# Prompt attention: the order of logits, turned rows and index scores on TensorE

## The chip, the core and the metric

The kernel runs on one core of a Trainium2 chip. The metric is the device time of one execution in microseconds (us). The engines are TensorE (PE in the profile, with its weight loads as PEld), VectorE (DVE), ScalarE (ACT), GpSimd (POOL) and SyncE (SP, which only issues transfers here). Each takes its own instructions in the order in which the program writes them and waits for the others through semaphores.

## The reference

One decoder layer over 2048 prompt tokens and 8 short samples, in float32. The change is in the sparse attention of the prompt. For each block of 128 queries:

```python
dots  = einsum('bthd,bsd->bths', qi, ki_all) * D_IDX ** -0.5       # 4 index heads
score = einsum('bths,bth->bts', relu(dots), wi * H_I ** -0.5)       # then causal
_, sel = top_k(score, 256)                                          # 256 keys of each query
logits = q . k_sel * HD_A ** -0.5 + bias                            # 8 heads, 2 kv heads
p = softmax(where(valid, logits, -inf));  o = p . v_sel
```

The kernel does not gather: it finds each query's threshold by a search over the scores, makes a mask of it (0 or -1e30) and takes the attention over all keys up to the diagonal with that mask added.

## The kernel before

`build` runs seven phases, one after the other: input projection, RWKV and convolution, prompt attention, sample attention, output projection, FFN up, FFN down. The change touches only prompt attention (`attention_prompt`), which the trace shows from 1680 to 3140 us.

The 2048 prompt rows are 16 tiles of 128. Tile a has 128 (a + 1) keys. One loop, `slots()` (L2444), sets the order of work on every engine. It goes through i from -1 to 17 and, for each i, through eight head places h = 0 to 7. In slot (i, h) three tiles are under way at once:

- tile a = i - 2 is attended at head place h: its softmax rows are turned and multiplied with V (`attend`, L2611);
- tile i (and i - 1) is in the search for its threshold: each test counts over a row of scores, then sets the next candidate. VectorE takes tests 0 to 12 and 18 to 20, ScalarE tests 13 to 17 and 21 to 31 (`VECTOR_SHARE`, `SCALAR_SHARE`, `SCALAR_LATER`, L2451). Test 18 on VectorE starts from ScalarE's result of test 17 (L2788 waits for L2708);
- tile n = i + 1 is got ready. At h = 2 (`TURN`) TensorE turns its query, key and index rows (L2656 to L2662), with ScalarE's copies between. From h = 3 (`SCORE`) on, one chunk of up to 512 keys of its index scores is made in each slot, so 1 to 4 slots for n = 3 to 15. A chunk is two score pairs (`ap_kiT,ap_qiT`, L2599) in the same two PSUM banks, 4 and 5. The second pair can start only when ScalarE has taken the first through ReLU (L2753), and the next head's turned rows need the same two banks, so they wait for the second pair's ReLUs (`act(scores)`). A slot later VectorE weighs the chunk (L2910, L2913).

The logits of tile a (`logits`, L2601, `ap_kT,ap_qT`) are made ahead of their use, for a pair of heads at a time. `ahead(a, h)` says which pair: in slots h = 0, 1 pair 1 of tile a, in 2, 3 pair 2, in 4, 5 pair 3, in 6, 7 pair 0 of tile a + 1. The even slot makes the keys up to 1024 (half 0), the odd slot those above 1024 (half 1, empty for tiles 0 to 7). VectorE reads them from PSUM banks 0 to 3, adds mask and bias and keeps the maximum (`reduce`, L2836, instructions of L2857). At the end of every odd slot, behind the tests of that slot, ScalarE takes the exponentials of the next pair's first head (L2695), for which the next slot's `attend` waits. `attend` itself alternates groups of up to four turned 128x128 blocks (L2620), ScalarE's copy of them (L2724, `ap_PT`) and the products with V. ScalarE puts one test between two such copies where there are three groups or more, and the rest of the slot's tests behind the ReLUs.

So ScalarE's order in slot h is: copies of `attend(a, h)` (with tests between), copies of the turned rows (h = 2), the four ReLUs of the chunk, the rest of the tests, in odd slots the exponentials.

TensorE's order in slot h is: logits of this slot, at h = 0 the turned outputs of tile a - 1 (L2631, which wait for VectorE's L2778), `attend(a, h)`, at h = 2 the turned rows of tile n, from h = 3 on the scores of tile n.

A matmul in float32 is shown in the trace as two passes, so "x4" of logits or scores is two matmuls (two heads, or two index heads).

Of the kernel before, what the change touches and what calls it, by code (L numbers as in the profile page):

```python
# [2317 lines left out]
def attention_prompt(nc, ident, t):  # L2318
# [5 lines left out]
    with ExitStack() as ctx:  # L2324
# [3 lines left out]
        QT = SEQ // P  # L2328
        NH, D = 8, 64
# [88 lines left out]
        def ahead(a, h):  # L2418

            return (a, h // 2 + 1) if h // 2 + 1 < NH // 2 else (a + 1, 0)  # L2420

        def half_chunks(a, half):

            return [(c, at, n) for c, (at, n) in enumerate(logit_chunks(a)) if c // 2 == half]
# [9 lines left out]
        def logit_names(a, pair, half):  # L2434

            return [f"L{a}_{pair}_{c}_{x}" for c, _, _ in half_chunks(a, half) for x in range(2)]
# [51 lines left out]
        pe_n, act_n, vec_n = [], [], []  # L2488
        for i, h, a, n in slots():
            if a is not None:  # L2490
                if a == 0 and h == 0:
                    pe_n += logit_names(0, 0, 0)
                    vec_n += reduce_names(0, 0, 0)
                    act_n += ["E0_0"]
                a2, pair = ahead(a, h)
                if a2 < QT:
                    pe_n += logit_names(a2, pair, h % 2)
                if h == 0 and a:
                    pe_n += [f"oT{a - 1}"]
                pe_n += [f"{k}{a}_{h}_{g}" for k, g in pv_order(a)]  # L2500
                act_n += ([f"o{a - 1}"] if h == 0 and a else [])
                for g, some in enumerate(copies_between(a, scalar_tests(i, h))[0]):
                    act_n += [f"e{a}_{h}_{g}"] + ([f"E{a}_{h + 1}"] if g == 0 and h % 2 == 0 else []) + scalar_test_names(some)
                vec_n += vector_test_names(i, vector_tests(i, h)[:1])
                if h == 0 and a:
                    vec_n += [f"rc{a - 1}", f"on{a - 1}"]
                if a2 < QT:
                    vec_n += reduce_names(a2, pair, h % 2)
            if n is not None:
                if h == TURN:  # L2510
                    pe_n += [f"Tq{n}", f"Tk{n}"]
                    vec_n += [f"{k}{n}" for k in ("r", "nq", "nk", "ni", "gq", "gi", "wi")]
                act_n += {0: [f"sq{n}"], 1: [f"std{n}"], TURN: [f"q{n}", f"k{n}"]}.get(h, [])
                if h == 1:
                    vec_n += [f"ss{n}"]
                c = scored(n, h, SCORE)
                if c is not None:
                    pe_n += [f"S{n}_{c}_{hp}" for hp in range(2)]
                    act_n += [f"R{n}_{c}_{x}" for x in range(4)]
                c = scored(n, h, WEIGH)  # L2520
                if c is not None:
                    vec_n += [f"A{n}_{c}_{x}" for x in range(4)]
                if h == NH - 1:
                    vec_n += [f"M{n}"]
            vec_n += vector_test_names(i, vector_tests(i, h)[1 if a is not None else 0:])
            act_n += scalar_test_names(copies_between(a, scalar_tests(i, h))[1] if a is not None else scalar_tests(i, h))
            if a is not None and h % 2 and ahead(a, h)[0] < QT:
                act_n += [f"E{ahead(a, h)[0]}_{2 * ahead(a, h)[1]}"]
            if 2 <= i - 1 < QT:
                vec_n += {NH - 4: [f"{k}{i - 1}" for k in CLOSE], NH - 3: [f"{k}{i - 1}" for k in PICK]}.get(h, [])  # L2530
            elif h == NH - 3 and 0 <= i - 1 < QT:
                vec_n += [f"mk{i - 1}"]
# [60 lines left out]
        @block.tensor  # L2593
        def _(pe):
            vec = lambda name: pe.wait_ge(*vec_s.at(name, 0))
            act = lambda name: pe.wait_ge(*act_s.at(name, 0))

            def mul(out, lhsT, rhs, start=True, stop=True):
                return pe.matmul(out, lhsT, rhs, start=start, stop=stop, skip_group_check=True)  # L2599

            def logits(a, pair, half):  # L2601
                for c, at, n in half_chunks(a, half):
                    for x in range(2):
                        before = l_ring[f"L{a}_{pair}_{c}_{x}"][1]
                        if before:
                            vec(read(before))
                    for x in range(2):
                        name, r = f"L{a}_{pair}_{c}_{x}", slice(64 * x, 64 * x + 64)
                        mul(pb[l_ring[name][0]][:, 0:n], qT[r, a % 4, pair, :], kT[r, at:at + n]).then_inc(*pe_s.step(name))

            def attend(a, h):  # L2611
                for kind, g in pv_order(a):
                    name = f"{kind}{a}_{h}_{g}"
                    if kind == "P":
                        b, before = p_ring[name]
                        if before:
                            act("e" + before[1:])
                        act(f"E{a}_{h}")
                        for x, k in enumerate(groups(a)[g]):
                            mm = pe.transpose(pb[4 + b][:, x * P:(x + 1) * P], lg[:, h, k * P:(k + 1) * P], ident)  # L2620
                    else:
                        b, _ = p_ring[f"P{a}_{h}_{g}"]
                        act(f"e{a}_{h}_{g}")
                        for x, k in enumerate(groups(a)[g]):
                            mm = mul(pb[6][:, HEADS[h] * D:(HEADS[h] + 1) * D], PT[:, b, x * P:(x + 1) * P], V[:, k, 64 * (h % 2):64 * (h % 2) + 64], k == 0, k == a)
                    mm.then_inc(*pe_s.step(name))

            def turn_outputs(a):
                vec(f"on{a}")
                for b in range(4):  # L2630
                    mm = pe.transpose(pb[7][:, b * P:(b + 1) * P], o_sb[:, 2 * b:2 * b + 2, :].rearrange("p h d -> p (h d)"), ident)  # L2631
                mm.then_inc(*pe_s.step(f"oT{a}"))

            pe.wait_ge(v_ld, 16)
            scores = None
            for i, h, a, n in slots():
                if a is not None:
                    if a == 0 and h == 0:
                        logits(0, 0, 0)

                    a2, pair = ahead(a, h)
                    if a2 < QT:
                        logits(a2, pair, h % 2)
                    if h == 0 and a:
                        turn_outputs(a - 1)
                    if scores:
                        act(scores)
                    attend(a, h)
                if n is not None and h == TURN:
                    vec(f"gi{n}")  # L2650
                    if a:
                        act(f"o{a - 1}")
                    if n:
                        act(f"k{n - 1}")
                    for b in range(4):
                        mm = pe.transpose(pb[7][:, b * P:(b + 1) * P], qkn[:, n % 2, b, :], ident)  # L2656
                    mm.then_inc(*pe_s.step(f"Tq{n}"))
                    act(f"q{n}")
                    for b in range(2):
                        pe.transpose(pb[7][:, b * P:(b + 1) * P], z[:, n % 2, 768 + b * P:768 + (b + 1) * P], ident)  # L2660
                    pe.transpose(pb[7][:, 2 * P:3 * P], qkn[:, n % 2, 4, :], ident)
                    pe.transpose(pb[7][:, 3 * P:4 * P], kin[:, n % 2, :, :].rearrange("p a d -> p (a d)"), ident).then_inc(*pe_s.step(f"Tk{n}"))  # L2662
                    act(f"k{n}")
                c = scored(n, h, SCORE)
                if c is not None:
                    at, m = chunks(keys(n))[c]
                    scores = f"R{n}_{c}_3"
                    for hp in range(2):

                        if c or hp:  # L2670
                            act(f"R{n}_{c if hp else c - 1}_{1 if hp else 3}")
                        elif n:
                            act(f"R{n - 1}_{len(chunks(keys(n - 1))) - 1}_3")
                        for o in range(2):
                            mm = mul(pb[4 + o][:, 0:m], qiT[64 * o:64 * o + 64, hp, :], kiT[64 * o:64 * o + 64, at:at + m])
                        mm.then_inc(*pe_s.step(f"S{n}_{c}_{hp}"))
            turn_outputs(QT - 1)
# [925 lines left out]
```

## Time and profile before

| | us |
|---|---|
| median of 3 runs | 5892.16 |
| lowest and highest | 5880.57, 5895.83 |
| the profiled execution, its own time | 5878.52 |
| its span in the trace | 5876.9 |
| prompt attention in it (1680 to 3140) | 1460 |
| TensorE busy over the whole span | 4806.7 (82%) |
| VectorE, ScalarE busy over the whole span | 2559.8 (44%), 1922.0 (33%) |

The 82% for TensorE is a mean over phases with different limits. In the 40 slices of the page it stands at 9 tenths in the FFN phases at the end and at 4 to 8 tenths in prompt attention (slices 12 to 21), where the granted clock of TensorE is at 5 to 8 tenths. Only the trace of that phase says what a change in it does.

### The profile page before, as it was taken

The page shows a single profiled execution, that of the slowest core. Times are in us where ns is not written, and L with a number is a line of the kernel's source. Part 1 is how long each engine was busy: PE and PEld are TensorE (multiplying, and loading weights), DVE is VectorE, ACT ScalarE, POOL GpSimd, SP SyncE. Part 2 cuts the span into 40 slices and gives each one's busy share as a digit, 9 for nine tenths or more (in the row PEclk, how much of TensorE's full clock was granted, in tenths as well). Part 3 has the DMA queues.
Part 4 walks back from the last instruction along what each step waited for, and adds up shares of the span by engine and source line. Part 5 has one row for each costly group of instructions (what it writes and reads, how often), then busy time and mean ns, then how long its engine had stood idle before and what let it go on. Part 6 is the DMA issues. An engine that isn't in the chain of part 4 may idle for free. (4 is left out here: it accounts for less than half of the span.)

```text
span 5876.9 us, 68429 instructions
## 1 busy us (share of the span) xinstructions
PE 4806.7 (82%) x25599; PEld 3724.2 (63%) x25599; DVE 2559.8 (44%) x5248; ACT 1922.0 (33%) x3231; POOL 300.7 (5%) x463
## 2 busy tenths in 40 slices
PE   7999499997635667777776368879999999899999
PEld 5666388886513345455554135668888888788877
DVE  2111267775557767778851653323222222212133
ACT  2110133333236656656664522222111111101043
POOL 0000300000000000000001000010000000000000
PEclk9999599998755555566788678889999999999999
DMA  3110400000020000000003012452111111434321
GB/s 137 57 45 35 51 13 15 13 12 8 6 76 15 12 11 9 11 7 5 3 4 107 0 72 115 149 158 67 44 44 44 44 44 44 159 117 153 107 71 59
DMA packets 316770, 315.20 MB, mean 54 GB/s; under 512 B 144955, under 2 KB 266266, under 8 KB 310170
## 3 DMA queue, kind: packets, MB, share of 16 engines
q1 hardware_dynamic: 286713, 175.80, 11.3%
q0 software_dynamic: 29856, 136.76, 6.4%
q8 instruction: 123, 2.02, 0.2%
q14 instruction: 78, 0.63, 0.0%
HBM read 211.29 MB, written 102.33 MB: 53 GB/s over the span
## 5 line engine op out<-in xcount | busy, mean ns | idle before, releaser
L728 PE MATMUL fu_ps<-fu_h_hi,fu_w_lo 128*128 128x512 f32 (+1 forms) x1760 | 652.5, 371 | 34.0 <-DVE fu_h_lo L785 31.0
L729 PE MATMUL fu_ps<-fu_h_lo,fu_w_hi 128*128 128x512 f32 (+1 forms) x1760 | 651.1, 370 | 0.0
L730 PE MATMUL fu_ps<-fu_h_hi,fu_w_hi 128*128 128x512 f32 (+1 forms) x1760 | 650.0, 370 | 0.0
L2599 PE MATMUL ap_ps<-ap_V,ap_PT 128*128 128x64 f32 x2176 | 408.7, 352 | 218.2 <-ACT ap_PT L2724 217.8
L2599 PEld LDWEIGHTS ap_ps<-ap_V,ap_PT 128*128 128x128 f32 x2176 | 375.4, 261 | 271.8 <-ACT ap_PT L2724 271.8
L968 PE MATMUL fd_ps<-fd_w_lo,fd_a_hi 128*128 128x512 f32 (+1 forms) x1088 | 427.8, 393 | 21.0 <-DVE fd_w_lo L1099 18.1
L970 PE MATMUL fd_ps<-fd_w_hi,fd_a_hi 128*128 128x512 f32 (+1 forms) x1088 | 425.9, 391 | 0.0
L969 PE MATMUL fd_ps<-fd_w_hi,fd_a_lo 128*128 128x512 f32 (+1 forms) x1088 | 425.9, 391 | 0.0
L728 PEld LDWEIGHTS fu_ps<-fu_h_hi,fu_w_lo 128*128 128x128 f32 x1760 | 335.4, 191 | 93.2 <-issue 35.3
L729 PEld LDWEIGHTS fu_ps<-fu_h_lo,fu_w_hi 128*128 128x128 f32 x1760 | 335.5, 191 | 56.3
L730 PEld LDWEIGHTS fu_ps<-fu_h_hi,fu_w_hi 128*128 128x128 f32 x1760 | 335.1, 190 | 56.8
L2620 PE MATMUL ap_ps<-ident,ap_lg 128*128 128x128 f32 x1088 | 221.9, 351 | 126.3 <-ACT ap_lg L2695 111.7
L2808 DVE TENSOR_SCALAR_CACHE_REDUCE ap_seen<-ap_sc,ap_srch 128x384 bf16<-128x384 f32 (+13 forms) x210 | 310.1, 1477 | 5.3
L2620 PEld LDWEIGHTS ap_ps<-ident,ap_lg 128*128 128x128 f32 x1088 | 172.7, 190 | 212.7 <-ACT ap_lg L2695 156.1
L2702 ACT ACTIVATE ap_sgn<-ap_sc,ap_srch 128x384 bf16<-128x384 f32 (+13 forms) x224 | 292.4, 1305 | 2.9
L761 ACT ACTIVATE fu_gpre<-fu_ps 128x512 f32<-128x512 f32 x88 | 52.5, 599 | 718.6 <-PE fu_ps L730 718.6
L307 PE MATMUL pi_psz<-pi_w_rows,pi_hT 128*128 128x512 f32 (+3 forms) x816 | 264.9, 485 | 0.0
L799 DVE TENSOR_SCALAR fu_gate<-fu_gpre,fu_cw 128x2048 f32<-128x2048 f32 x22 | 29.6, 1347 | 535.1 <-ACT fu_gprs L761 486.3
L1442 PE MATMUL rw_ps<-cv_up,cv_diag 128*128 (+1 forms) x1984 | 245.8, 275 | 0.0
L968 PEld LDWEIGHTS fd_ps<-fd_w_lo,fd_a_hi 128*128 128x128 f32 (+1 forms) x1088 | 202.5, 186 | 67.7 <-issue 18.2
L2599 PE MATMUL ap_ps<-ap_kT,ap_qT 64*128 64x512 f32 (+3 forms) x640 | 226.7, 840 | 10.8 <-ACT ap_kiT L2743 4.1
L1442 PEld LDWEIGHTS rw_ps<-cv_up,cv_diag 128*128 128x128 f32 x1984 | 234.7, 192 | 0.9
(533 smaller groups left out, 8464.8 us busy)
## 6 DMA issues: line engine op xcount, KB each, us to landing
fd_x<-x SPq DMA_DIRECT2D x48, 512.0 KB, 4.7
aT<-fu_gate POOLq DMA_DIRECT2D x22, 1056.0 KB, 8.0
fu_w_raw<-in_ffn_up SPq DMA_DIRECT2D x44, 512.0 KB, 5.1
fd_a<-aT SPq DMA_DIRECT2D x32, 704.0 KB, 4.8
x<-fd_x POOLq DMA_DIRECT2D x32, 512.0 KB, 3.0
zT<-pi_zc POOLq DMA_DIRECT2D x44, 256.0 KB, 2.3
fd_w_raw<-in_ffn_down SPq DMA_DIRECT2D x10, 1024.0 KB, 12.5
za<-pi_za POOLq DMA_DIRECT2D x16, 546.0 KB, 3.1
```

The lines of the kernel that those rows point to most:

```text
L307: mm = pe.matmul(psz[0:n, bank[name], 0:m], hT[:, k, cols(t)], w_rows[:, k, at:at + m], start=(k == 0), stop=(k == KD - 1))
L728: pe.matmul(out, wl, hh, start=(k == 0), stop=False)
L729: pe.matmul(out, wh, hl, start=False, stop=False)
L730: mm = pe.matmul(out, wh, hh, start=False, stop=(k == KD - 1))
L968: pe.matmul(out, a_hi[:, s, k, 0:n], w_lo[:, k, cols], start=first, stop=False)
L969: pe.matmul(out, a_lo[:, s, k, 0:n], w_hi[:, k, cols], start=False, stop=False)
L970: return pe.matmul(out, a_hi[:, s, k, 0:n], w_hi[:, k, cols], start=False, stop=last)
L1442: return pe.matmul(out, lhsT, rhs, start=start, stop=stop, skip_group_check=True)
L2599: return pe.matmul(out, lhsT, rhs, start=start, stop=stop, skip_group_check=True)
L2620: mm = pe.transpose(pb[4 + b][:, x * P:(x + 1) * P], lg[:, h, k * P:(k + 1) * P], ident)
L2702: act.activation(sgn[:, 0:keys(g)], sc[:, g % 3, 0:keys(g)], ACT.Sign, bias=state[:, NCAND:NCAND + 1], accum_out=s2[:, 0:1]).then_inc(*act ...
L2808: dve.tensor_scalar(seen[:, 0:keys(i)], row, col(CAND), 0.0, ALU.is_ge, ALU.add, accum_out=got).then_inc(*vec_s.step(f"t{i}_{r}"))
```

## The change

On TensorE alone, the logits that slot h + 1 needs are made at the end of slot h's `attend`, and no longer at the start of slot h + 1. `after(a, h)` names them. What stands between those two places is the rest of slot h: the turned rows of tile n at h = 2 and its scores at h = 3 to 6. The logits now stand in front of both. No instruction is added, removed or resized, and the order on VectorE, ScalarE, GpSimd and SyncE is the same; PSUM banks are the same too.

```diff
+        def after(a, h):
+            return ahead(a, h + 1) if h + 1 < NH else ahead(a + 1, 0)
...
                 a2, pair = ahead(a, h)
-                if a2 < QT:
+                if a == 0 and h == 0:
                     pe_n += logit_names(a2, pair, h % 2)
...
+                a2, pair = after(a, h)
+                if a2 < QT:
+                    pe_n += logit_names(a2, pair, 1 - h % 2)
...
                     a2, pair = ahead(a, h)
-                    if a2 < QT:
+                    if a == 0 and h == 0:
                         logits(a2, pair, h % 2)
                     if h == 0 and a:
                         turn_outputs(a - 1)
                     if scores:
                         act(scores)
                     attend(a, h)
+                    a2, pair = after(a, h)
+                    if a2 < QT:
+                        logits(a2, pair, 1 - h % 2)
                 if n is not None and h == TURN:
```

`pe_n` is the list that numbers TensorE's steps for the semaphore; the second part is the code that issues them. In slots without turned rows or scores (h = 0, 1, 7, and all slots of tiles 13 to 15) the two places are the same and nothing moves.

TensorE in tile a = 11 (n = 14), from the end of `attend` in slot 2 to the scores of slot 3. `ap_kT,ap_qT` are logits, `ap_kiT,ap_qiT` scores, `ap_qkn`, `ap_z`, `ap_kin` the rows to be turned. Before:

```order
L2599 MATMUL ap_ps<-ap_V,ap_PT 128x64 x8
L2656 MATMUL ap_ps<-ident,ap_qkn 128x128 x4
L2660 MATMUL ap_ps<-ident,ap_z 128x128 x2
L2661 MATMUL ap_ps<-ident,ap_qkn 128x128
L2662 MATMUL ap_ps<-ident,ap_kin 128x128
L2599 MATMUL ap_ps<-ap_kT,ap_qT 128x512 x2
L2620 MATMUL ap_ps<-ident,ap_lg 128x128 x8
L2599 MATMUL ap_ps<-ap_V,ap_PT 128x64 x4
L2620 MATMUL ap_ps<-ident,ap_lg 128x128 x4
L2599 MATMUL ap_ps<-ap_V,ap_PT 128x64 x8
L2599 MATMUL ap_ps<-ap_kiT,ap_qiT 128x512 x4
L2599 MATMUL ap_ps<-ap_kT,ap_qT 128x512 x4
```

The same stretch now (line numbers of the changed kernel: L2606 for logits, scores and V, L2627 for the turned blocks):

```order
L2606 MATMUL ap_ps<-ap_V,ap_PT 128x64 x8
L2606 MATMUL ap_ps<-ap_kT,ap_qT 128x512 x2
L2666 MATMUL ap_ps<-ident,ap_qkn 128x128 x4
L2670 MATMUL ap_ps<-ident,ap_z 128x128 x2
L2671 MATMUL ap_ps<-ident,ap_qkn 128x128
L2672 MATMUL ap_ps<-ident,ap_kin 128x128
L2627 MATMUL ap_ps<-ident,ap_lg 128x128 x8
L2606 MATMUL ap_ps<-ap_V,ap_PT 128x64 x4
L2627 MATMUL ap_ps<-ident,ap_lg 128x128 x4
L2606 MATMUL ap_ps<-ap_V,ap_PT 128x64 x8
L2606 MATMUL ap_ps<-ap_kT,ap_qT 128x512 x4
L2606 MATMUL ap_ps<-ap_kiT,ap_qiT 128x512 x4
```

The two matmuls of slot 3's logits have gone in front of the eight instructions that turn rows, and slot 4's four matmuls in front of the scores.

The end of slot 6 of the same tile, where the score chunk has 384 keys and the logits belong to tile 12. Before:

```order
L2599 MATMUL ap_ps<-ap_V,ap_PT 128x64 x8
L2599 MATMUL ap_ps<-ap_kiT,ap_qiT 128x384 x4
L2599 MATMUL ap_ps<-ap_kT,ap_qT 128x512 x2
L2599 MATMUL ap_ps<-ap_kT,ap_qT 128x128 x2
L2620 MATMUL ap_ps<-ident,ap_lg 128x128 x8
```

Now:

```order
L2606 MATMUL ap_ps<-ap_V,ap_PT 128x64 x8
L2606 MATMUL ap_ps<-ap_kT,ap_qT 128x512 x2
L2606 MATMUL ap_ps<-ap_kT,ap_qT 128x128 x2
L2606 MATMUL ap_ps<-ap_kiT,ap_qiT 128x384 x4
L2627 MATMUL ap_ps<-ident,ap_lg 128x128 x8
```

Four logit matmuls have gone in front of four score matmuls, and slot 7's turned blocks now follow the scores directly.

## Rows read from the trace of the kernel before

**Rows 1.** Stretches: busy PE, PEld, DVE, ACT, POOL, granted clock, DMA share, GB/s.

```profile
1680.00:3140.00 1460.00, 993.52 (x4416) 685.98 (x4416) 1025.90 (x2710) 906.57 (x1770) 29.25 (x48) 0.64 0.04 11
2644.00:2764.00 120.00, 87.86 (x383) 61.70 (x382) 92.15 (x204) 77.22 (x129) 1.82 (x3) 0.66 0.01 4
```

**Rows 2.** Waits in 1680 to 3140: total us, times, longest.

```profile
DVE ap_lg L2857 <- PE ap_ps L2599: 253.4, 44, 13.6
ACT ap_rl L2753 <- PE ap_ps L2599: 207.9, 80, 5.3
PE ap_ps L2620 <- ACT ap_lg L2695: 111.7, 39, 6.6
DVE ap_srch L2788 <- ACT ap_srch L2708: 78.8, 12, 12.1
PE ap_ps L2631 <- DVE ap_o L2778: 37.5, 14, 5.7
```

**Rows 3.** Timeline of tile 11, slot 3 into slot 4 (start, length, idle before).

```profile
2693.54 2.08 PE L2599 MATMUL ap_ps<-ap_kiT,ap_qiT 64*128 64x512 f32 x4
2695.66 1.09 ACT L2753 ACTIVATE ap_rl<-ap_ps 128x512 f32<-128x512 f32 x2 [4.73 <-PE ap_ps L2599]
2696.80 2.08 PE L2599 MATMUL ap_ps<-ap_kiT,ap_qiT 64*128 64x512 f32 x4 [1.19 <-ACT ap_rl L2753]
2698.93 1.08 ACT L2753 ACTIVATE ap_rl<-ap_ps 128x512 f32<-128x512 f32 x2 [2.17 <-PE ap_ps L2599]
...
2700.73 0.69 DVE L2857 CUSTOM_DVE_ANT_0 ap_lg<-ap_ps,ap_msk 128x512 f32<-128x512 f32 x1 [8.70 <-PE ap_ps L2599]
...
2701.91 1.56 ACT L2695 ACTIVATE ap_lg<-ap_lg,ap_neg 128x1536 f32<-128x1536 f32 x1
...
2703.70 1.07 PE L2620 MATMUL ap_ps<-ident,ap_lg 128*128 128x128 f32 x8 [1.90 <-ACT ap_lg L2695]
```

**Rows 4.** Timeline of tile 11, slot 4 into slot 5.

```profile
2712.93 1.09 ACT L2753 ACTIVATE ap_rl<-ap_ps 128x512 f32<-128x512 f32 x2 [2.92 <-PE ap_ps L2599]
...
2722.98 1.97 PE L2599 MATMUL ap_ps<-ap_V,ap_PT 128*128 128x64 f32 x8 [3.90 <-ACT ap_PT L2724]
```

**Rows 5.** Timeline of tile 11, slot 5 into slot 6.

```profile
2731.16 1.09 ACT L2753 ACTIVATE ap_rl<-ap_ps 128x512 f32<-128x512 f32 x2 [4.73 <-PE ap_ps L2599]
...
2738.13 0.15 DVE L2788 TENSOR_SCALAR ap_srch<-ap_srch 128x1 f32<-128x1 f32 x1 [5.66 <-ACT ap_srch L2708]
```

**Rows 6.** Timeline of tile 11, slot 2 into slot 3.

```profile
2679.47 0.60 ACT L2739 ACTIVATE ap_qT<-ap_ps 128x512 f32<-128x512 f32 x1 [2.91 <-PE ap_ps L2656]
...
2687.48 1.97 PE L2599 MATMUL ap_ps<-ap_V,ap_PT 128*128 128x64 f32 x8 [1.46 <-ACT ap_PT L2724]
```

**Rows 7.** Timeline of tile 11, slots 6 and 7 and the next tile's start.

```profile
2751.88 0.87 ACT L2753 ACTIVATE ap_rl<-ap_ps 128x384 f32<-128x384 f32 x2 [1.75 <-PE ap_ps L2599]
...
2755.94 0.42 DVE L2910 TENSOR_SCALAR ap_sc<-ap_rl,ap_wi 128x384 f32<-128x384 f32 x1
...
2763.75 0.66 PE L2631 MATMUL ap_ps<-ident,ap_o 128*128 128x128 f32 x4 [2.76 <-DVE ap_o L2778]
```

**Rows 8.** Logit batches of 512 and 1024 keys, two of each size.

```profile
2418.15 2.08 PE L2599 MATMUL ap_ps<-ap_kT,ap_qT 64*128 64x512 f32 x4 [3.23 <-DVE ap_neg L2863]
...
3049.25 1.13 PE L2599 MATMUL ap_ps<-ap_kT,ap_qT 64*128 64x512 f32 x4
...
3061.17 3.79 PE L2599 MATMUL ap_ps<-ap_kT,ap_qT 64*128 64x512 f32 x8 [3.35 <-DVE ap_mxs L2857]
...
3113.98 1.99 PE L2599 MATMUL ap_ps<-ap_kT,ap_qT 64*128 64x512 f32 x8
```

**Rows 9.** First score pairs of 512 keys, first and last of 23.

```profile
1735.59 2.08 PE L2599 MATMUL ap_ps<-ap_kiT,ap_qiT 64*128 64x512 f32 x4
...
2849.09 2.08 PE L2599 MATMUL ap_ps<-ap_kiT,ap_qiT 64*128 64x512 f32 x4
```

**Rows 10.** Granted clock (third figure from the end) in slot 4 of tile 11.

```profile
2704.00:2711.00 7.00, 4.37 (x36) 3.75 (x33) 6.51 (x14) 5.57 (x9) 0.00 (x0) 1.00 0.01 4
```

## Prediction

> **What bounds the kernel now.** I read the view of stretches first. Prompt attention takes 1460 us of the span, and in it no engine is full: TensorE is busy 994 us, VectorE 1026, ScalarE 907 [rows 1]. In tile 11, which takes 120 us, they are busy 88, 92 and 77 us [rows 1]. So what sets the end is a loop of waits between engines, and the view of waits says which. The largest is VectorE waiting for logits, 253 us [rows 2]. It is also the one that this change shortens, so the question is whether anything waits for VectorE there.
>
> The timeline answers it. I follow tile 11 and look, at every wait, at what the engine that is waited for did just before.
>
> Slot 3, whose chunk is the first: ScalarE has copied the last turned group, TensorE makes the last V products and then the first score pair, for which ScalarE stands idle 4.73 us [rows 3]. Two ReLUs, second pair (TensorE waits 1.19 for its banks, ScalarE 2.17 for it), two ReLUs, the slot's tests, then the exponentials, for which TensorE's next turned blocks wait [rows 3]. The logits stand between the second pair and those blocks, while ScalarE is at ReLUs and tests: they are hidden there. VectorE gets them only after 8.70 us of idleness [rows 3], but neither ScalarE nor TensorE then waits for VectorE.
>
> Slot 4: ScalarE idle 2.92 before its first ReLU, later TensorE idle 3.90 for a copy that stands behind ScalarE's tests [rows 4]. Slot 5: ScalarE idle 4.73 before its first ReLU; its test 17 ends the chain, and VectorE, idle for 5.66 us, starts test 18 in the moment it is there [rows 5]. Slot 2: ScalarE idle 2.91 for the turned rows, later TensorE idle 1.46 for a copy behind tests [rows 6].
>
> So from slot 2 to slot 5 the path is ScalarE, last V products, scores, ScalarE; VectorE is beside it with some us to spare. From test 18 on it turns: VectorE runs on to the outputs of the tile, and TensorE waits 2.76 us for them at the start of the next [rows 7]. The sum over all tiles says that this pattern is general: VectorE waits for test 17 in 12 tiles, 78.8 us together, and TensorE for the outputs 14 times, 37.5 us [rows 2].
>
> **The change, part by part.** No work is added or taken away, so every term is a move.
>
> *(1) Logits in front of scores, slots 3, 4, 5.* They leave a place where ScalarE's ReLUs and tests hide them and come between the last V products and the first score pair, which is on the path. ScalarE's idle time before its first ReLU grows by their length, and with it everything behind: ReLUs, tests 13 to 17, 30 and 31, the exponentials, test 18.
>
> The price of a batch: 512 keys take 2.08 us and 1024 keys 3.79 at half clock, so 512 keys more cost 1.71, or 0.43 for each 128 keys; at full clock 1.99 - 1.13 = 0.86, or 0.215 [rows 8]. In a stream behind other matmuls the start-up part of a batch overlaps, so I price by these slopes.
>
> How many blocks of 128 keys are moved, by `ahead` and the number of score chunks (1 for n = 3, 2 for 4 to 7, 3 for 8 to 11, 4 from 12; tile a has a + 1 blocks, the even slot's batch at most 8 of them, the odd slot's the rest):
> - end of slot 3, tiles 0 to 12: 1 + 2 + ... + 8 + 5 x 8 = 76 blocks
> - end of slot 4, odd slot's part, tiles 8 to 12: 1 + 2 + 3 + 4 + 5 = 15
> - end of slot 5, of tile a + 1, for a = 5 to 12: 7 + 7 x 8 = 63
>
> *(2) Logits in front of the turned rows, slot 2.* Non-empty from tile 8 on: 1 + 2 + 3 + 4 + 5 = 15 blocks. ScalarE waits for the turned rows [rows 6] and goes straight from their copies to its tests, so this too is paid in full.
>
> Together 76 + 15 + 63 + 15 = 169 blocks: 169 x 0.4275 = 72 us at half clock (1.2 GHz), 169 x 0.215 = 36 at full clock. Which clock? Of the 28 first score pairs of a full chunk that stand behind V products, 23 took 2.08 us [rows 9], the half-clock length of rows 8; the moved batches now start where these started. So 72, less a few us.
>
> *(3) Logits in front of scores, slot 6.* 3 + 4 + 5 + 6 = 18 blocks (tiles 9 to 12), 8 us at half clock. Here I charge nothing: VectorE sets the pace. In tile 11 the last ReLU of that chunk ends at 2752.75 and VectorE takes it up at 2755.94 [rows 7], 3.2 us later, and the moved batch is 5 blocks, 2.1 us. If that cover is gone, 8 us more.
>
> *(4) The wait for the chunk's last ReLUs is bare.* TensorE used the time of the second pair of ReLUs (1.08 us [rows 3]) for the logits. Now it waits. In slots 3 and 5 the next blocks wait for the exponentials anyway [rows 3]; in slot 4 the copy of the next blocks waits for tests [rows 4]. Nothing.
>
> *(5) VectorE has its logits earlier*, by about the length of the two score pairs with their gap, 2.08 + 1.19 + 2.08 = 5.4 us [rows 3]. It will stand idle 5.4 us longer for test 17 instead. Nothing gained, unless VectorE is the later one (a rival). TensorE could now also wait for VectorE to free PSUM banks 0 to 3 before the scores, but in tile 11 VectorE had long been idle by then (8.70 us [rows 3]). Nothing.
>
> *(6) The clock.* After the second score pair and the logits (some 5 us of wide matmuls without a gap) the eight turned blocks at 2703.70 took 1.07 us [rows 3], and the granted clock was at its upper level, 2.4 GHz, from 2704 to 2711 [rows 10]. Now the logits and the first score pair make a stretch of the same length, and the clock should rise sooner, so that the second pair, on the path, runs at 1.13 instead of 2.08 us, as equal shapes do in rows 8. There are 13 slots with a full batch of 8 blocks in front of scores (6 at the end of slot 3, 7 of slot 5), so at most 13 x 0.95 = 12 us; in return the last V products a few us later may lose it. The bounds for this term are 0 and, if the moved logits themselves ran at the upper clock throughout, 36. I take 12.
>
> The Trainium skill speaks to this: by "TensorE: Matmul & The Clock Gate", Part 1, the array's clock is throttled by default and activity releases it, so denser work runs faster. By that rule alone the sum would go towards 36; by the row of the first score pairs, which ran at half clock right behind busy V products, it stays near 60.
>
> Sum: 72 - 12 = **60 us slower**. On the profiled execution's own 5878.5 that gives 5938.5. That execution lies 13.6 below the median of 5892.2 and just below the lowest of the three runs; against the median it is 5952. I give **5950**.
>
> **The rivals.** What a measurement of this kernel can tell from no change is about 0.3%, 18 us.
>
> *Half price.* Logits and first pair together lift the clock early enough that most of what is moved runs at 2.4 GHz: +36, 5928. For it: the rise in rows 3. Against it: V products directly ahead did not bring the scores to full clock in 23 of 28 cases. It decides from about half of the moved blocks at the upper clock. The rule of the Trainium skill cited in (6), "TensorE: Matmul & The Clock Gate", Part 1, leads the same way.
>
> *Full price and slot 6.* The clock gives nothing and the cover of (3) fails: 72 + 8 = 80, 5972. For it: the tests of ScalarE do not get shorter with any clock. Against: 3.2 us of cover.
>
> *Absorbed.* The delays end in slack: TensorE and ScalarE wait for VectorE at each tile's start (37.5 us [rows 2]). That would be 5892. Against it: VectorE itself waited for test 17 before, so its end moves with ScalarE's.
>
> *VectorE was the bound* (the other side). Where VectorE is the later one at test 18, logits 5.4 us sooner shorten the tile. If that held in the 13 tiles whose order changes, 13 x 5.4 = 70 us less, 5822. It decides from the point where VectorE's wait for test 17 is 0. It is so in 2 of the 14 searched tiles; in the other 12 it averages 6.6 us [rows 2].
>
> That the change does not do what it says can be ruled out: the order shows the moves, and only them.
>
> **How the numbers follow.** Forecast (+45 to +75) 0.63; half price (+20 to +45) 0.18; full price and more (above +75) 0.08; absorbed 0.06; VectorE the bound 0.05. The first three are slower by over 0.3%: 0.89. Absorbed is within: 0.06. Faster 0.05. The range reaches to half price and to full price, each from the edge of the runs seen: 5880 + 36 = 5916 and 5896 + 80 = 5976; I give 5920 to 5974.
>
> **What the profile of the changed kernel would show.** For (1): ScalarE's wait before ReLUs, 207.9 us over 80, grows by some 60 us; in slots 3 and 5 of tile 11 from 4.73 to about 8. For (5): VectorE's wait for logits falls well below 253 and its wait for test 17 rises above 79. For (2): ScalarE's wait for the turned rows grows by 1.7 us in tile 11. For (3): the wait of TensorE for the outputs stays. For (6): second score pairs of 512 keys at 1.13 instead of 2.08 in some slots. Prompt attention as a whole takes about 1520 us, and nothing outside it moves. Wrong would be the prediction if ScalarE's waits before its first ReLUs grew and the tiles did not.

## The result and the profile after

| | before | after |
|---|---|---|
| median (runs) | 5891.6 (4) | 5929.89 (4) |
| lowest and highest | 5880.57, 5895.83 | 5925.49, 5931.53 |
| the profiled execution, its span | 5878.52, 5876.9 | 5930.43, 5928.8 |

The ratio is 1.0067, with a 95% interval of 1.0049 to 1.0084: the change costs 38 us (29 to 50). The two spans differ by 51.9 us, and 50.7 of that lies between the output of tile 0 and the output of tile 15 (1376.5 before, 1427.2 after). Part of it is chance: the profiled execution of before is a short one, and a second one, from a kernel with the same order, had 1379.9 in that stretch and a span of 5889.4. Beside that one the stretch grew by 47.3 us. That kernel is `c_before` below, "the control".

First the groups of the page of after that the change could touch (busy us and mean ns of one, then idle time before them and its releaser):

```profile
L2606 PE MATMUL ap_ps<-ap_V,ap_PT 128*128 128x64 f32 x2176 | 431.1, 366 | 212.0 <-ACT ap_PT L2734 208.7
...
L2627 PE MATMUL ap_ps<-ident,ap_lg 128*128 128x128 f32 x1088 | 234.2, 366 | 192.1 <-ACT ap_lg L2705 165.1
...
L2606 PE MATMUL ap_ps<-ap_kT,ap_qT 64*128 64x512 f32 (+3 forms) x640 | 238.1, 878 | 3.9 <-DVE ap_mxs L2867 3.4
```

The same groups of before, where the V products are L2599 and the turned blocks L2620:

```profile
L2599 PE MATMUL ap_ps<-ap_V,ap_PT 128*128 128x64 f32 x2176 | 408.7, 352 | 218.2 <-ACT ap_PT L2724 217.8
...
L2620 PE MATMUL ap_ps<-ident,ap_lg 128*128 128x128 f32 x1088 | 221.9, 351 | 126.3 <-ACT ap_lg L2695 111.7
...
L2599 PE MATMUL ap_ps<-ap_kT,ap_qT 64*128 64x512 f32 (+3 forms) x640 | 226.7, 840 | 10.8 <-ACT ap_kiT L2743 4.1
```

The work is the same in number, and none of these groups became cheaper. The moved logits did not run at the upper clock: the 30 batches that now stand directly in front of scores take 83.4 us together, and by the granted clock TensorE was at its upper level in 2% of it.

The waits of after, from 1680 to 3190 us (total, times, longest), answer to [rows 2]:

```profile
ACT ap_rl L2763 <- PE ap_ps L2606: 260.8, 80, 8.2
PE ap_ps L2606 <- ACT ap_PT L2734: 208.7, 150, 5.1
DVE ap_lg L2867 <- PE ap_ps L2606: 206.5, 44, 12.4
...
PE ap_ps L2627 <- ACT ap_lg L2705: 165.1, 41, 6.6
DVE ap_srch L2798 <- ACT ap_srch L2718: 109.2, 12, 13.6
...
ACT ap_qT L2749 <- PE ap_ps L2666: 52.1, 16, 5.1
...
PE ap_ps L2638 <- DVE ap_o L2788: 23.9, 10, 4.1
```

ScalarE's wait before its ReLUs has grown from 207.9 to 260.8 us. VectorE waits 47 us less for logits, as the change intends, and pays it back elsewhere: its wait for ScalarE's test 17 has grown from 78.8 to 109.2 us. TensorE's wait for the exponentials has grown from 111.7 to 165.1, since it is done with its own work sooner and stands where the logits stood. Its wait for the outputs (L2638 for L2788) has fallen from 37.5 to 23.9 us.

One slot shows the mechanism. The timeline of after, tile 11, slot 3 into slot 4, the stretch of [rows 3]:

```profile
2723.46 3.52 PE L2606 MATMUL ap_ps<-ap_V,ap_PT 128*128 128x64 f32 x16
...
2726.90 3.79 PE L2606 MATMUL ap_ps<-ap_kT,ap_qT 64*128 64x512 f32 x8
...
2729.12 0.69 DVE L2867 CUSTOM_DVE_ANT_0 ap_lg<-ap_ps,ap_msk 128x512 f32<-128x512 f32 x1 [9.48 <-PE ap_ps L2606]
...
2730.47 1.92 PE L2606 MATMUL ap_ps<-ap_kiT,ap_qiT 64*128 64x512 f32 x4
...
2732.44 1.09 ACT L2763 ACTIVATE ap_rl<-ap_ps 128x512 f32<-128x512 f32 x2 [8.14 <-PE ap_ps L2606]
...
2733.58 1.13 PE L2606 MATMUL ap_ps<-ap_kiT,ap_qiT 64*128 64x512 f32 x4 [1.19 <-ACT ap_rl L2763]
2734.75 1.08 ACT L2763 ACTIVATE ap_rl<-ap_ps 128x512 f32<-128x512 f32 x2 [1.23 <-PE ap_ps L2606]
2735.72 1.68 ACT L2712 ACTIVATE ap_sgn<-ap_sc,ap_srch 128x1664 bf16<-128x1664 f32 x1
```

ScalarE now stands idle for 8.14 us instead of 4.73 [rows 3]. That is 3.41 us more. The logits in front took 3.79 us, half-clock length by [rows 8]. But the second pair took 1.13 us instead of 2.08, and ScalarE waited 1.23 for it instead of 2.17. From the end of the last V products to the test behind the ReLUs it is 8.82 us (2726.90 to 2735.72). Before it was 6.36: from 2693.54 [rows 3] to the same test at 2699.90. So of 3.4 us put in front, 0.94 came back.

In tile 3, where the batch is small, nearly all of it comes back. Timeline of after, tile 3, slot 3, with 512 keys of logits:

```profile
1914.19 2.08 PE L2606 MATMUL ap_ps<-ap_kT,ap_qT 64*128 64x512 f32 x4
1916.06 1.26 PE L2606 MATMUL ap_ps<-ap_kiT,ap_qiT 64*128 64x512 f32 x4
1917.37 1.08 ACT L2763 ACTIVATE ap_rl<-ap_ps 128x512 f32<-128x512 f32 x2 [5.13 <-PE ap_ps L2606]
...
1918.51 1.13 PE L2606 MATMUL ap_ps<-ap_kiT,ap_qiT 64*128 64x512 f32 x4 [1.19 <-ACT ap_rl L2763]
...
1920.65 0.83 ACT L2712 ACTIVATE ap_sgn<-ap_sc,ap_srch 128x640 bf16<-128x640 f32 x1
```

1914.19 to 1920.65 is 6.46 us; before it was 6.36 with no logits there (1916.75 to 1923.11). Both pairs have become short, the first too. Over all full chunks (28 first and 28 second pairs of 512 keys; mean length, and how many took at most 1.2 us):

| | first pairs | second pairs |
|---|---|---|
| before | 1.96 us, 2 | 2.01 us, 2 |
| after | 1.60 us, 8 | 1.43 us, 19 |

That gives back 28 x (0.36 + 0.58) = 26 us, where I had counted 12. The control has 2.01 us for both, so beside it the gain is 28.

Slot 4 of the same tile shows the other side of the clock. Its moved batch has 4 blocks, 1.71 us by [rows 8], but ScalarE's wait before the first ReLU grew by 2.87 us, from 2.92 [rows 4] to 5.79. Before, TensorE had the upper clock there [rows 10]; in after the granted clock is at its lower level all through that slot.

### The profile page after: what moved, and what is told of

Same layout as the page of the kernel before. It is cut to its first block and busy times, and to the rows that moved or that the text cites. A ratio compares the mean times of both kernels' runs of the same rounds, so it can differ in the third digit from the quotient of the medians.

```text
span 5928.8 us, 68434 instructions
## 1 busy us (share of the span) xinstructions
PE 4819.4 (81%) x25599; PEld 3753.2 (63%) x25599; DVE 2561.6 (43%) x5248; ACT 1920.9 (32%) x3231; POOL 300.2 (5%) x463
## 5 line engine op out<-in xcount | busy, mean ns | idle before, releaser
L2606 PE MATMUL ap_ps<-ap_V,ap_PT 128*128 128x64 f32 x2176 | 431.1, 366 | 212.0 <-ACT ap_PT L2734 208.7
L2606 PEld LDWEIGHTS ap_ps<-ap_V,ap_PT 128*128 128x128 f32 x2176 | 398.8, 275 | 264.7 <-ACT ap_PT L2734 264.7
L2627 PE MATMUL ap_ps<-ident,ap_lg 128*128 128x128 f32 x1088 | 234.2, 366 | 192.1 <-ACT ap_lg L2705 165.1
L2627 PEld LDWEIGHTS ap_ps<-ident,ap_lg 128*128 128x128 f32 x1088 | 182.0, 199 | 273.3 <-ACT ap_lg L2705 202.6
L2606 PE MATMUL ap_ps<-ap_kT,ap_qT 64*128 64x512 f32 (+3 forms) x640 | 238.1, 878 | 3.9 <-DVE ap_mxs L2867 3.4
```

## The experiments

Two theories stood after the result. *Place and clock*: each moved block of logits costs its half-clock length in front of ScalarE's ReLUs, and the score pairs behind it give part of it back through the clock. The expectations below call the first half of it alone the path theory, and both halves the clock theory. *Something else*: the +38 us is near the rival *half price*, yet the moved logits stayed at the lower clock, so the cost might come not from TensorE's time but from something else that the move changes (a bare wait, VectorE's earlier logits), or from one of the moves alone. The cover theory is point (3) of the prediction, the absorbed theory its rival. VectorE as the bound is out by the waits above: it waits longer for test 17, and no tile became shorter by more than 1.2 us.

### One part of the move at a time

Each run is compared with runs of before that were made beside it, so the time of before differs a little from run to run.

```diff
+        EARLY = (2,)      # then (3,), (4, 5), (6,)
...
-                    if a2 < QT:
+                    if a2 < QT and ((a == 0 and h == 0) or (h - 1) % NH not in EARLY):
                         logits(a2, pair, h % 2)
...
+                    a2, pair = after(a, h)
+                    if a2 < QT and h in EARLY:
+                        logits(a2, pair, 1 - h % 2)
```

Only the logits at the end of slot 2, in front of the turned rows:

> Only the move in front of the turned rows (end of slot 2, 15 blocks of 128 keys, tiles 8 to 12); everything else in the order of before. Path theory: ScalarE waits longer for the turned rows, tile periods 8 to 12 grow by 0.4, 0.9, 1.3, 1.7, 2.1 us, +6 us in all at half clock (3 at full). Absorbed theory: tile periods unchanged.

Measured 5889.83 against 5889.77 for before, ratio 1.000 (0.999 to 1.001): nothing, give or take 6 us. ScalarE's wait for the turned rows did grow, from 43.2 to 52.1 us, the same as in after; the time can't tell the +6 of my sum from nothing. In its profile the stretch from tile 0 to tile 15 is 10.2 us longer than in the control, but the profiled execution, 5897.08, is the longest of its ten.

Only slot 3:

> Only the move in front of the scores at the end of slot 3 (76 blocks, tiles 0 to 12). Path theory at half clock: +32 us, and the score pairs behind the moved logits keep their 2.08 us. Clock theory: both score pairs behind the logits run at or near 1.13 us, which gives back up to 1.9 us of the 3.4 in each full slot: +12 to +16 us, and tiles 1 to 4 do not change at all. VectorE-bound theory: tiles get up to 5 us shorter.

Measured 5907.86, ratio 1.0033 (1.0023 to 1.0043): +19 us (14 to 25). By half-clock length alone 76 blocks would cost 32, which is outside of that interval. The clock theory is the nearer one, and its signs are there: first pairs 1.72 us in the mean, second pairs 1.64, and tiles 1 to 3, with small batches, did not grow. The +12 to +16 that it gave is too little, though: only 5 first and 13 second pairs of 28 came to 1.2 us or less.

Only slots 4 and 5:

> Only the moves at the ends of slots 4 and 5 (15 + 63 = 78 blocks, tiles 5 to 12). Path theory at half clock: +33 us. Clock theory: +20 to +25, since only the seven full batches in front of slot 5's scores lift the clock, those of slot 4 are short. Tiles 1 to 4 have none of it and stay as they were.

Measured 5908.52, ratio 1.0034 (1.0021 to 1.0046): +20 us (12 to 27), as the clock theory has it, where half-clock length alone gives 33.

Only slot 6:

> Only the move at the end of slot 6 (18 blocks, tiles 9 to 12). Cover theory: VectorE sets the pace there, so 0 +- 2 us. Path theory without cover: +8 us at half clock, tile periods 9 to 12 longer by 1.3, 1.7, 2.1, 2.6 us.

Measured 5883.85, ratio 0.9989 (0.9979 to 0.9999): -6 us (-12 to -1). The +8 us of a failed cover is excluded. The rows fit the cover, in a way that I had not announced. ScalarE's ReLUs do come later, as the wait before them grew (219.6 us beside 212.4 in the control), but TensorE's wait for VectorE's outputs, 37.5 us in [rows 2], has shrunk (waits, 1680 to 3190 us):

```profile
PE ap_ps L2640 <- DVE ap_o L2790: 26.8, 11, 4.1
```

The delay seems to end in this wait, which is there anyway. That nothing is paid rests on the times alone: in the profile tiles 10 to 12 are some 2 us longer each than in the control, but the profiled execution, 5893.66, is again the longest of its ten. Why the median came out 6 us lower stays open.

The four parts add up to 33 us, beside 38 for the whole. Each is known to some 6 us, so the sum is known to some 12.

### The moved batches twice, in the old place and in the new one

Every batch that has scores near it is computed twice into the same bank; the result is the same.

```diff
+                        if twice:
+                            mul(pb[l_ring[name][0]][:, 0:n], qT[r, a % 4, pair, :], kT[r, at:at + n])
```

Behind the scores, the order of before:

> Order of before, but every logits batch that the change moves in front of scores (172 blocks of 128 keys) is computed twice, behind the scores where it was. Path theory: the logits are hidden there behind ReLUs and tests, so a second copy costs little: 0 to +8 us for 172 blocks that are worth 37 us at full clock and 73 at half. If logits cost the same wherever they stand: +37 or more.

Measured 5886.95 against 5886.2, ratio 1.000 (0.999 to 1.0009). Twice the logits cost nothing there.

In front of the scores, the order of after:

> Order of after, with the same batches computed twice, in front of the scores. Path theory: the second copy is paid in full, 154 blocks outside slot 6, by the clock that they get: +33 us at full clock over the time of after, +66 at half; so +71 to +104 over before. Clock theory: near the lower end, since the longer stretch has the clock up by its second half and the score pairs of slot 4, too, get to 1.13 us.

Measured 5974.94, ratio 1.0157 (1.014 to 1.0174): +92 us (82 to 102), some 53 more than after by the two ratios (give or take 14, by their intervals). The waits of this kernel, 1680 to 3190 us:

```profile
ACT ap_rl L2765 <- PE ap_ps L2606: 299.4, 80, 10.5
```

and its timeline in tile 11, slot 3:

```profile
2747.45 5.33 PE L2606 MATMUL ap_ps<-ap_kT,ap_qT 64*128 64x512 f32 x16
...
2752.51 1.13 PE L2606 MATMUL ap_ps<-ap_kiT,ap_qiT 64*128 64x512 f32 x4
```

Sixteen passes took 5.33 us, not twice 3.79, and the first pair behind them ran at full-clock length. ScalarE's wait before its ReLUs is 87 us longer than in the control. These two runs settle what is paid for in this kernel: TensorE's time in front of the ReLUs. The same added work is free behind the score pairs, some 5 us later in the same engine's queue.

### The clock by itself

If wide matmuls raise the clock for the pairs behind them, filler matmuls in gaps of before's order should make it faster. One in the gap between the two pairs (its result is not used, the output is as before):

```diff
+                        if hp and a:
+                            m7 = min(512, keys(a))
+                            mul(pb[7][:, 0:m7], qT[0:64, a % 4, 0, :], kT[0:64, 0:m7])
```

> Order of before, and one added wide matmul (up to 512 keys, into a PSUM bank that is free then, its result not used) between the two score pairs, where TensorE waits for ReLUs (1.19 us). It moves nothing. Clock theory: TensorE streams without a gap from the first pair to the logits, the clock rises sooner, second pairs at 1.13 instead of 2.08 in many slots: 10 to 25 us less. If the clock has no part in it: 0 to +10 us.

Measured 5894.45, ratio 1.0016 (1.0006 to 1.0026): +9 us (4 to 15). Missed. The timeline of this kernel, tile 11, slot 3:

```profile
2693.64 2.08 PE L2608 MATMUL ap_ps<-ap_kiT,ap_qiT 64*128 64x512 f32 x4
2695.51 1.91 PE L2608 MATMUL ap_ps<-ap_kT,ap_qT 64*128 64x512 f32 x2
...
2696.91 2.00 PE L2608 MATMUL ap_ps<-ap_kiT,ap_qiT 64*128 64x512 f32 x4
```

Its two passes took 1.91 us, more than the gap of 1.19, but they overlap both pairs: the second pair starts 3.27 us after the first, and before it was 3.26 [rows 3]. So the filler did not stand in the way here, and the second pair still stayed near half-clock length (2.00; over all 28 full chunks the mean is 1.96, beside 2.01). A filler in the gap was not enough to raise the clock for it. Nor does the profile show the +9 us in the slots that have a filler: from tile 0 to tile 15 it is 7.6 us longer than the control, and 7 us of this lie in tile 15, which has none. There the last 16 passes of V products took 3.52 us instead of 1.96. The cause of the +9 us stays open.

Two fillers in front of the first turned group's V products, in slots 3 to 7:

```diff
+                        if g == 0 and a and 3 <= h:
+                            m7 = min(512, keys(a))
+                            for _ in range(2):
+                                mul(pb[7][:, 0:m7], qT[0:64, a % 4, 0, :], kT[0:64, 0:m7])
```

> Order of before, and two added wide matmuls (results not used) in slots 3 to 7 in front of the wait for the first copied group, where TensorE often stands idle for ScalarE. Clock theory: V products and first score pairs, on the path, come to full clock: first pairs at 1.1 to 1.9 instead of 2.08 us, 20 to 60 us less. If the clock has no part in it, or the fillers stand in the way: 0 to +60 us.

Measured 5948.25, ratio 1.0109 (1.0092 to 1.0126): +64 us. Of the first pairs 22 of 28 still took 2.05 us or more. The fillers were in the way themselves, so the time says nothing for or against the clock theory. But neither filler run brought the pairs to the upper clock, so what raises it is not shown by these two runs.

### Unused matmuls in front of the scores, logits left in place

Before's order, plus as many matmuls of the same sizes as after moves in front of scores, in the place where after has its logits:

```diff
+                    if a is not None and after(a, h)[0] < QT:
+                        a3, p3 = after(a, h)
+                        for _, at3, n3 in half_chunks(a3, 1 - h % 2):
+                            for x in range(2):
+                                r3 = slice(0, 64)
+                                mul(pb[7][:, 0:n3], qT[r3, a3 % 4, p3, :], kT[r3, at3:at3 + n3])
```

> Order of before, the logits stay behind the scores; in front of the scores of slots 3 to 6 stand matmuls of the same number and size as after has there, with a result that is not used (one change to the kernel's work: it is added to). Path theory: what costs is TensorE's time in front of the scores, whatever it computes, so about the time of after less its turned-row part: +30 to +45 us. If the earlier logits had been worth something to VectorE in after, this one would be slower than after by that much (up to 5 us in each of 13 tiles).

Measured 6019.52 against 5884.99, ratio 1.023 (1.0214 to 1.0245): +135 us, far above what I expected. Its timeline, tile 11, slot 3:

```profile
2781.46 6.34 PE L2608 MATMUL ap_ps<-ap_kT,ap_qT 64*128 64x512 f32 x7
...
2787.60 1.06 PE L2608 MATMUL ap_ps<-ap_kT,ap_qT 64*128 64x512 f32 x1
```

Seven passes took 6.34 us, 0.9 each, and the eighth ends at 2788.66, 7.20 us after the first began; the real logits take 3.79 for eight. I had put both matmuls on the same 64 rows; the real ones alternate between rows 0 to 63 and 64 to 127. A further pass adds about 0.86 us there (7.20 for eight, 6.34 for seven), twice the 0.43 of [rows 8]. So the 154 blocks outside slot 6 are 2 x 154 x 0.4275 = 132 us, an estimate that leaves the clock out, beside 135 measured. The wait before the ReLUs grew as much (1680 to 3190 us; the view names no releaser for nine of the 80, and gives them as "remote"):

```profile
ACT ap_rl L2771 <- PE ap_ps L2608: 256.5, 71, 11.5
...
ACT ap_rl L2771 <- remote: 89.2, 9, 11.7
```

Together they are 345.7 us, 133 more than in the control. Again TensorE's time in front of the scores is what is paid, whatever it computes. How much VectorE gains from logits that come earlier can't be read from this run any more.

The control is before's order, written through the same code as the variants:

> Control: the order of before, written through the variants' code. Same time as before (within 0.2%). Its profile is a second one of the same program: if the profile of before was a lucky one (it lies 10 us under the median of its runs), this one shows tiles 10 to 12 some us longer, as the profiles of the part moves do.

Measured 5888.93 against 5884.99, ratio 1.0004 (0.9994 to 1.0014). Its waits, 1680 to 3190 us, are the second sample of [rows 2]:

```profile
DVE ap_lg L2869 <- PE ap_ps L2608: 256.4, 43, 13.6
ACT ap_rl L2765 <- PE ap_ps L2608: 212.4, 80, 5.3
...
DVE ap_srch L2800 <- ACT ap_srch L2720: 78.7, 12, 12.1
...
PE ap_ps L2640 <- DVE ap_o L2790: 38.2, 14, 5.8
```

### The opposite move

If TensorE's time in front of ScalarE's ReLUs is what costs, something that already stands there should be moved out: the V products of a head's last group. They go between the two score pairs, where TensorE waits 1.19 us for ScalarE in any case, and at slot 2 between the two groups of turned rows.

```diff
-                    attend(a, h)
+                    late = n is not None and (h == TURN or scored(n, h, SCORE) is not None)
+                    attend(a, h, slice(0, -1) if late else slice(None))
...
+                        if hp and a is not None:
+                            attend(a, h, slice(-1, None))
+                        if hp == 0 and a is not None:
+                            for g in range(max(0, len(groups(a)) - 2), len(groups(a))):
+                                act(f"e{a}_{h}_{g}")
```

The last three lines make the first pair wait for ScalarE's copies of the head's last two groups.

> Order of before with the opposite move: in slots with scores or turned rows the last V products of the head (1 to 4 blocks, 0.5 to 2 us at half clock) go from in front of the first score pair to behind it, between the two pairs (and between the two groups of turned rows), where TensorE waits for ReLUs anyway. Path theory: the first pair starts sooner by their length less the copy that it must now wait for; 20 to 50 us faster than before. If the copies' wait takes it all: 0. By the absorbed theory: 0.

Measured 5849.65 against 5884.99, ratio 0.9943 (0.9929 to 0.9957): 34 us faster than before (25 to 42). Waits and tile 11, slot 3, of this kernel:

```profile
ACT ap_rl L2775 <- PE ap_ps L2610: 181.7, 79, 3.9
```

```profile
2649.71 2.08 PE L2610 MATMUL ap_ps<-ap_kiT,ap_qiT 64*128 64x512 f32 x4
...
2651.72 1.97 PE L2610 MATMUL ap_ps<-ap_V,ap_PT 128*128 128x64 f32 x8
2651.84 1.08 ACT L2775 ACTIVATE ap_rl<-ap_ps 128x512 f32<-128x512 f32 x2 [3.02 <-PE ap_ps L2610]
...
2653.62 2.08 PE L2610 MATMUL ap_ps<-ap_kiT,ap_qiT 64*128 64x512 f32 x4
...
2655.75 1.08 ACT L2775 ACTIVATE ap_rl<-ap_ps 128x512 f32<-128x512 f32 x2 [2.82 <-PE ap_ps L2610]
```

ScalarE waits 3.02 us instead of 4.73 for the first pair, and 2.82 instead of 2.17 for the second, as 1.97 us of V products don't quite fit into the 1.19 us gap. Part of the gain is at slot 2: ScalarE's wait for the turned rows is 20.6 us in this kernel and 43.4 in the control.

The same on top of the changed order:

> The order of after with the same move of the last V products, to stand behind the first score pair. Path theory: logits now run while ScalarE copies the last group, and so are partly hidden in front of the scores: 20 to 60 us less than after, so -20 to +20 against before.

Measured 5882.26, ratio 0.9994 (0.9985 to 1.0004): level with before, and some 43 us better than after by the two ratios. The two moves add up within their intervals: -34 and +38 make +4, and -4 (-9 to +2) was measured.

## Why the prediction was right, and where it was off

The direction and the mechanism were right. The measured +38 us lies between the sum of +60 and the rival at half price, +36, and much nearer to the rival, though not by the rival's mechanism. By the steps:

**(1), the move in front of the scores:** right as a mechanism. In tile 11 ScalarE's wait went from 4.73 to 8.14 in slot 3 and to 8.01 in slot 5, as announced (about 8), and the moved batch has its half-clock length. The wait before all ReLUs grew by 52.9 us, by 48.4 beside the control; announced was 60. The doubled batches show that the place is what costs: 0 us behind the scores, +53 in front.

**(2), in front of the turned rows:** the wait grew from 43.2 to 52.1 us with that part alone. In tile 11 it went from 2.91 to 5.12, where 1.7 more was announced. The part's 6 us can't be told from nothing in the time.

**(3), slot 6 at nothing:** right; alone it cost nothing, rather -6. The sign that I gave for it failed: TensorE's wait for the outputs did not stay, it fell from 37.5 to 23.9 us.

**(4), the bare wait, and (5), VectorE's earlier logits, at nothing:** TensorE's wait for the exponentials grew by 53 us and VectorE's for logits fell by 47. The sum comes out with TensorE's time and the clock alone, so nothing speaks for a price of either. But they were not tried by themselves, and a price of some 10 us would hide in the intervals.

**(6), the clock, is the step that was mis-sized.** I gave it 12 us, for the second pairs of 13 slots with a full batch. It gave 26 in the profile: second pairs of 512 keys ran at 1.2 us or less in 19 of 28 cases, not 13, and first pairs, which I had left out, gave 28 x 0.36 = 10 us. I counted only batches of 1024 keys, and in tile 3 the clock rose behind one of 512 too. With 26 in place of 12 the sum is 72 - 26 = 46, inside the measured 29 to 50 and close to the 47.3 us of the stretch beside the control. That it fits so well is partly luck: the sum still leaves out what the clock took away elsewhere, such as the extra 1.2 us in slot 4 of tile 11. My argument for half clock was that first pairs behind V products ran at 2.08 [rows 9]. It held for the moved logits, which now start where these pairs started. It did not hold for the pairs behind the logits, and no first pair of before stood behind logits.

That reading agrees with the Trainium skill, "TensorE: Matmul & The Clock Gate", Part 1, by which activity releases the throttle: with logits in front of the pairs, the mean length of the second pairs fell from 2.01 to 1.43 us. What I made of it was too little. The +36 of the rival is nearest to the measurement, but that is luck: half price meant that most of what is moved runs at the upper clock. The moved logits did not (2% of their 83.4 us); some of the pairs behind them did.

**The rivals.** Full price and slot 6 is out by the parts. Absorbed is out: +19 and +20 for two parts alone, and 0 lies outside of both intervals. VectorE as the bound is out by its waits. One thing stays open, since no filler raised the clock where it was meant to: how much faster before would be with short pairs alone. The clock's part is read from the lengths of the pairs in the traces; no run changed the clock and nothing else.

The control shows the limit of reading one profile: between two executions with the same order single tiles 10 to 12 differed by up to 2 us, and the rest of the program, outside these tiles, by 9 (4500.4 and 4509.5).

## What to carry to other kernels

In a queue that is taken in order, what a batch costs depends on what stands behind it: before moving work forward, look at which engine waits for what is now behind, and whether that one is on the path. The wait that shrinks (VectorE's for logits, the largest in the profile) says nothing about the time if its engine goes on to wait elsewhere. The better question is what can be moved *out* from in front of the critical engine's release and into a gap that is there anyway; here that was 34 us.

## What was unexpected of the hardware

Two float32 matmuls with 64 contraction rows cost half when they alternate between the two halves of the array's rows: eight passes of 512 columns in 3.79 us [rows 8], seven in 6.34 when all are on one half (both at the lower clock). The Trainium skill, "TensorE: Matmul & The Clock Gate", Part 3, says that small matmuls placed in distinct row groups run at the same time; these rows agree, and I should have priced my fillers by it.

A busy TensorE did not always mean the upper clock. In before, 23 of 28 first pairs ran at 2.08 us right behind V products, which in tile 11, slot 3, had kept TensorE busy for 3.5 us. With the logits in front, 19 of 28 second pairs ran at 1.2 us or less. And it is paid for in part: V products and turned blocks took 22 and 12 us more in after than in before (10 and 5 more than in the control), for the same number of the same shapes. The stretches of after in tile 11, slot 3, to the next turned blocks (granted clock third figure from the end):

```profile
2723.00:2730.00 7.00, 7.00 (x28) 5.31 (x28) 0.88 (x3) 1.24 (x3) 0.00 (x0) 0.50 0.00 0
2730.00:2736.00 6.00, 3.52 (x10) 0.64 (x6) 3.71 (x9) 2.33 (x5) 0.00 (x0) 0.78 0.00 0
2736.00:2739.00 3.00, 0.00 (x0) 0.00 (x0) 1.92 (x6) 2.97 (x4) 0.00 (x0) 0.50 0.00 0
2739.00:2742.00 3.00, 2.47 (x12) 2.27 (x12) 2.86 (x7) 1.73 (x4) 0.00 (x0) 0.50 0.00 0
```

The clock is at its lower level, 1.2 GHz (0.50), under V products and logits. It is up for part of the stretch of the scores (0.78 in the mean; the first pair took 1.92 us and the second 1.13). It is down in the whole of the next stretch, in which TensorE is idle. The turned blocks behind that took 1.94 us; before, at the upper level, they took 1.07 [rows 3].
